# Moving 8 of 31 convolution taps to VectorE, and a token-major LayerNorm pipelined with its projection

## The chip, the cores and the metric

The kernel runs on all eight cores of one Trainium2 chip. Each core computes one of eight prompt sequences (2048 tokens) and 16 of 128 sample sequences (8 tokens each), together T = 2176 tokens in 17 token tiles of 128. No data passes between cores. The metric is the device time of the slowest core, in microseconds (us). A core has five engines with queues of their own: TensorE (PE; its weight loads are shown as PEld), VectorE (DVE), ScalarE (ACT), GpSimd (POOL) and SyncE (SP).

## The reference

One layer of a hybrid decoder. The parts that the change touches are the depthwise convolution of branch B, its LayerNorm and swish, and the projection w_pb:

```python
def layernorm(x, g, b):
    mu = jnp.mean(xf, axis=-1, keepdims=True)
    var = jnp.mean(jnp.square(xf - mu), axis=-1, keepdims=True)
    y = (xf - mu) * lax.rsqrt(var + EPS)
    return (y * g + b).astype(x.dtype)
...
    glu = ga * jax.nn.sigmoid(gb)
    cv, new_buf = causal_depthwise_conv(glu, conv_buf, conv_w, conv_b)   # 31 taps per channel
    bb = jax.nn.silu(layernorm(cv, ln_c_g, ln_c_b)) @ w_pb + b_pb
    merged = jax.nn.sigmoid(g_a) * a + jax.nn.sigmoid(g_b) * bb
    return merged @ w_o, new_buf, chunk_v
```

Before it stand the modulation, a norm, the input projection (6 x 1024 columns) and the spatial gating of branch A; after it the output projection w_o, a second norm, a SwiGLU FFN (2816 wide) and a final norm. D_MODEL and W_B are 1024, that is 8 channel chunks of 128.

## The kernel before

All operations are recorded by `Rec.op` in program order with the keys of what they read and write; `emit` (L133) then issues each engine's instructions in that order and inserts a semaphore wait wherever an operation depends on an earlier one. Only PE on PE is left out (L163), so two VectorE instructions that depend on each other are separated by a wait too. Engines take their instructions strictly in the recorded order. The helpers `mm`, `tp`, `act`, `tt_`, `ts_`, `stt` and `cp` (L295 to L324) record one instruction each, so most rows of the trace bear a helper's line. PSUM has eight banks of 512 f32 columns: `next_bank` (L344) rotates over banks 0 to 3 for projections and convolution, banks 4 to 7 (`PS[2]`, `PS[3]`) are for transposes and statistics.

Activations are feature-major: CV and GP hold channels on partitions and tokens along the row, so a projection (`proj_fm_gen`, L525) takes a weight block as stationary and 512 token columns as moving operand. `ST512` (L287) cuts the tokens into four stretches of 512 and one of 128; a projection makes 8 units (output chunks) for each, of 8 matmuls, and hands each to an eviction function.

The convolution (L739 to L758): for each channel chunk c, VectorE builds `DG[c % 2]`, 31 diagonal matrices, with one tensor_tensor (L742). For each stretch 31 matmuls, one for each tap, with the shifted window of GP (prompt) or GS (samples) as moving operand, sum into one bank; ACT evicts it to CV with the bias (L757). The two DG buffers let VectorE build the matrix of a later channel while TensorE works on the present one.

LayerNorm and projection (L761 to L804): for each stretch, `ln_stats` squares CV on ACT and sums CV and its square over all channels with a matrix of ones into banks 4 and 5; `ln_apply` makes variance, square root (ACT) and reciprocal (VectorE, 512 wide) and applies them to each chunk with two tensor_tensor, then Silu on ACT back into CV. Then the projection with w_pb follows, whose eviction `evac_m` (L792) is one scalar_tensor_tensor in PSUM and one tensor_tensor into SA. The statistics of the next stretch are recorded ahead of the projection of this one.

Weights go through two slots, `Wb`, filled by DMAs from POOL's queue in recorded order: w_pb (L738), then w_o (L837), then w_ffn_in. `skewed` (L508) runs lists of stages as a software pipeline: at step n it records stage 0 of tile n, stage 1 of tile n-1 and so on. After the projection come `build_gt` (L808) and the output projection; x is loaded again by SP into the scratch region S once this is free.

Of the kernel before, what the change touches and what calls it, by code (L numbers as in the profile page):

```python
# [199 lines left out]
def build(dbg=()):  # L200
# [56 lines left out]
    mv = M.at("mv", [128, 2, 2], F32, o); o += 32  # L257
    epsT = M.at("epsT", [128, 1], F32, o); o += 32
    identb = M.at("identb", [128, 128], BF16, o); o += 256
    o = (o + 255) // 256 * 256  # L260
    CONST_END = o
    WOFF = [o, o + 16384]
# [4 lines left out]
    OFF_D = o; o += 43008  # L267
    OFF_S = o
    SCR_SIZE = (SB_LIMIT - SB_BASE) - OFF_S
    assert SCR_SIZE >= 23296, SCR_SIZE  # L270

    Wb = [M.at(f"W{i}", [128, 8192], BF16, WOFF[i]) for i in range(2)]

# [5 lines left out]
    def bank(i):  # L279
        return PS[i // 2][:, (i % 2) * 512:(i % 2) * 512 + 512]  # L280
# [8 lines left out]
    def tts(t0, w):  # L289
        return range(t0 // 128, (t0 + w + 127) // 128)  # L290
# [4 lines left out]
    def mm(out, lhsT, rhs, start, stop, reads, writes):  # L295
        R.op("pe", lambda e: e.matmul(out, lhsT=lhsT, rhs=rhs, start=start, stop=stop), reads=reads, writes=writes)  # L296
# [4 lines left out]
    def act(out, in_, func, reads, writes, bias=None, scale=None, accum_out=None):  # L301
        kw = {}
        if bias is not None:
            kw["bias"] = bias
        if scale is not None:
            kw["scale"] = scale
        if accum_out is not None:
            kw["accum_out"] = accum_out
        R.op("act", lambda e: e.activation(out=out, in_=in_, func=func, **kw), reads=reads, writes=writes)  # L309

    def tt_(eng, out, in0, in1, op, reads, writes):
        R.op(eng, lambda e: e.tensor_tensor(out=out, in0=in0, in1=in1, op=op), reads=reads, writes=writes)  # L312

    def ts_(eng, out, in0, s1, s2, op0, op1, reads, writes):
        if s2 is None:
            R.op(eng, lambda e: e.tensor_scalar(out=out, in0=in0, scalar1=s1, scalar2=None, op0=op0), reads=reads, writes=writes)
        else:
            R.op(eng, lambda e: e.tensor_scalar(out=out, in0=in0, scalar1=s1, scalar2=s2, op0=op0, op1=op1), reads=reads, writes=writes)

    def stt(out, in0, scalar, in1, op0, op1, reads, writes):  # L320
        R.op("dve", lambda e: e.scalar_tensor_tensor(out=out, in0=in0, scalar=scalar, in1=in1, op0=op0, op1=op1), reads=reads, writes=writes)  # L321

    def cp(eng, out, in_, reads, writes):
        R.op(eng, lambda e: e.tensor_copy(out=out, in_=in_), reads=reads, writes=writes)  # L324
# [10 lines left out]
    def wload(src3, kch, ncols):  # L335
        slot = wstate["n"] % 2
        wstate["n"] += 1
        v = wview(slot, kch, ncols)
        dma("pool", v, src3, [], [("W", slot, 0), ("W", slot, 1)], ("W", slot, 0))
        return slot, v  # L340
# [3 lines left out]
    def next_bank():  # L344
        b = psrot["n"] % 4
        psrot["n"] += 1
        return b
# [11 lines left out]
    R.op("dve", lambda e: e.memset(onesm, 1.0 / 1024.0), writes=[("onesm",)])  # L359
    R.op("dve", lambda e: e.memset(epsT, EPS), writes=[("epsT",)])  # L360
    cp("dve", identb, ident32, [("ident",)], [("identb",)])

    wa3 = w_ada.rearrange("(k p) n -> p k n", p=128)
    ADA = [M.at(f"ADA{i}", [128, KC, 1024], BF16, OFF_D + i * 16384) for i in range(2)]
# [110 lines left out]
    def drain(g):  # L475
        for _ in g:
            pass
# [3 lines left out]
    def newcol():  # L481
        ncnt["n"] += 1
        return ncnt["n"] % 64
# [21 lines left out]
            tt_("dve", tokv(dst_tile, tt), tokv(pt, tt), modv(msh, tt), ALU.add, pk + [("modT", msh)], dst_keys)  # L505
        return sa, sb, sc

    def skewed(stage_lists, pre=None):  # L508
        n = len(stage_lists[0])
        nt = len(stage_lists)  # L510
        for step in range(nt + n - 1):
            for si in range(n):
                t = step - si
                if 0 <= t < nt:
                    if si == 0 and pre is not None:
                        pre(t)
                    stage_lists[t][si]()
            yield
# [3 lines left out]
    def hkey(k, tt):  # L522
        return ("A", tt)

    def proj_fm_gen(slot, wv, kch, in_buf, in_key, njc, evac, sts=ST512):  # L525
        for j in range(njc):
            for (t0, w) in sts:
                b = next_bank()
                pb = bank(b)[:, 0:w]
                for k in range(kch):  # L530
                    rk = [("W", slot, 0), ("W", slot, 1)] + [in_key(k, tt) for tt in tts(t0, w)]
                    mm(pb, wv[:, k, j * 128:(j + 1) * 128], in_buf[:, k, t0:t0 + w], k == 0, k == kch - 1, rk, [("ps", b)])
                evac(j, t0, w, pb, ("ps", b))
                yield
# [201 lines left out]
    CV = M.at("CV", [128, KC, T], BF16, OFF_A)  # L736
    DG = [M.at(f"DG{i}", [128, 31, 128], BF16, OFF_S + i * 7936) for i in range(2)]
    slot_pb, wv_pb = wload(w_pb.rearrange("(k p) n -> p k n", p=128), KC, 1024)  # L738
    for c in range(KC):  # L739
        dg = DG[c % 2]  # L740
        kd = ("S", "dg", c % 2)
        tt_("dve", dg, identb.unsqueeze(1).to_broadcast([128, 31, 128]),  # L742
            vecT[:, c, R_CW:R_CW + 31].unsqueeze(2).to_broadcast([128, 31, 128]), ALU.mult, [("identb",), ("vecT",)], [kd])
        for (t0, w) in ST512:
            b = next_bank()
            pb = bank(b)[:, 0:w]
            if t0 < 2048:
                rk = [kd] + [("D", c, tt) for tt in range(max(0, (t0 - 30) // 128), (t0 + w - 1) // 128 + 1)]
                if t0 == 0:
                    rk.append(("D", "hist"))  # L750
                for k in range(31):
                    mm(pb, dg[:, k, :], GP[:, c, t0 + k:t0 + k + w], k == 0, k == 30, rk, [("ps", b)])
            else:
                rk = [kd, ("D", c, 16)] + [("D", "gsh", g) for g in range(4)]
                for k in range(31):
                    mm(pb, dg[:, k, :], GS[:, c, :, k:k + 8], k == 0, k == 30, rk, [("ps", b)])
            act(CV[:, c, t0:t0 + w], pb, AF.Identity, [("ps", b), ("vecT",)], [("A", c, tt) for tt in tts(t0, w)],  # L757
                bias=vecT[:, c, R_CB:R_CB + 1])  # L758
    dump("CV", CV, [128, KC, T], [("A", j, tt) for j in range(KC) for tt in range(NTT)])

    R.fence("S")  # L761
    SQ = [M.at(f"SQ{i}", [128, 512], BF16, OFF_S + i * 1024) for i in range(2)]
    MSQ = M.at("MSQ", [128, 512], F32, OFF_S + 2048)
    VAR = M.at("VAR", [128, 512], F32, OFF_S + 4096)
    RS = M.at("RS", [128, 512], F32, OFF_S + 6144)
    TMP = [M.at(f"TMP{i}", [128, 512], F32, OFF_S + 8192 + i * 2048) for i in range(2)]

    def ln_stats(t0, w):
        tk = list(tts(t0, w))
        for c in range(KC):  # L770
            ak = [("A", c, tt) for tt in tk]
            act(SQ[c % 2][:, 0:w], CV[:, c, t0:t0 + w], AF.Square, ak, [("S", "sq", c % 2)])
            mm(bank(4)[:, 0:w], onesm, CV[:, c, t0:t0 + w], c == 0, c == KC - 1, ak + [("onesm",)], [("ps", 4)])
            mm(bank(5)[:, 0:w], onesm, SQ[c % 2][:, 0:w], c == 0, c == KC - 1, [("S", "sq", c % 2), ("onesm",)], [("ps", 5)])

    def ln_apply(t0, w):
        tk = list(tts(t0, w))
        act(MSQ[:, 0:w], bank(4)[:, 0:w], AF.Square, [("ps", 4)], [("S", "msq")])
        tt_("dve", VAR[:, 0:w], bank(5)[:, 0:w], MSQ[:, 0:w], ALU.subtract, [("ps", 5), ("S", "msq")], [("S", "var")])
        act(VAR[:, 0:w], VAR[:, 0:w], AF.Sqrt, [("S", "var"), ("epsT",)], [("S", "var")], bias=epsT[:, 0:1], scale=1.0)  # L780
        R.op("dve", (lambda o2, i2: (lambda e: e.reciprocal(out=o2, in_=i2)))(RS[:, 0:w], VAR[:, 0:w]), reads=[("S", "var")], writes=[("S", "rs")])  # L781
        stt(bank(7)[:, 0:w], bank(4)[:, 0:w], -1.0, RS[:, 0:w], ALU.mult, ALU.mult, [("ps", 4), ("S", "rs")], [("ps", 7)])
        cp("dve", bank(6)[:, 0:w], RS[:, 0:w], [("S", "rs")], [("ps", 6)])
        for c in range(KC):
            ak = [("A", c, tt) for tt in tk]
            tm = TMP[c % 2][:, 0:w]
            kt = ("S", "tmp", c % 2)
            tt_("dve", tm, CV[:, c, t0:t0 + w], bank(6)[:, 0:w], ALU.mult, ak + [("ps", 6)], [kt])
            tt_("dve", tm, tm, bank(7)[:, 0:w], ALU.add, [kt, ("ps", 7)], [kt])
            act(CV[:, c, t0:t0 + w], tm, AF.Silu, [kt, ("vecT",)], ak, bias=vecT[:, c, R_LCB:R_LCB + 1], scale=vecT[:, c, R_LCG:R_LCG + 1])  # L790

    def evac_m(j, t0, w, pb, bk):  # L792
        kb = [("B", j, tt) for tt in tts(t0, w)]
# [2 lines left out]
        tt_("dve", SA[:, j, t0:t0 + w], pb, SA[:, j, t0:t0 + w], ALU.add, [bk] + kb, kb)  # L796

    ckey = lambda k, tt: ("A", k, tt)
    ln_stats(*ST512[0])
    for si, (t0, w) in enumerate(ST512):  # L800
        ln_apply(t0, w)
        if si + 1 < len(ST512):
            ln_stats(*ST512[si + 1])
        drain(proj_fm_gen(slot_pb, wv_pb, KC, CV, ckey, 8, evac_m, sts=[(t0, w)]))  # L804
    dump("S", CV, [128, KC, T], [("A", j, tt) for j in range(KC) for tt in range(NTT)])
    dump("M", SA, [128, KC, T], [("B", j, tt) for j in range(KC) for tt in range(NTT)])

# [170 lines left out]
```

How the kernel before makes its waits and increments, by code:

```python
    def emit(self):  # L133
# [33 lines left out]
                if waits.get(s, (0, 0))[1] < v:  # L167
                    waits[s] = (s, v)
            for i in o.deps_dma:
                s = dsem[ops[i].dma_key]
                v = ops[i].sem_val
                if waits.get(s, (0, 0))[1] < v:
                    waits[s] = (s, v)
            for s, v in waits.values():
                kk = (o.eng, s.num if hasattr(s, "num") else id(s))
                if waited.get(kk, 0) < v:
                    e.wait_ge(s, v)
                    waited[kk] = v
            ins = o.fn(e)
            if o.dma_key is not None:
                ins.then_inc(dsem[o.dma_key], 16)
            elif o.needs_inc:
                ins.then_inc(esem[o.eng], 1)
        return len(ops), len(dsem) + len(esem)
```

## Time and profile before

| | us |
|---|---|
| median of the runs (2; 1733.99 to 1737.06) | 1735.53 |
| the profiled execution | 1748.1 |
| its span on the slowest core (core 1) | 1747.1 |
| spans of the eight cores | 1728.6 to 1747.1 |
| convolution, 697.00 to 928.96 | 231.96 |
| LayerNorm and projection, 928.96 to 1123.48 | 194.52 |

All rows are of the profiled execution's slowest core. The time of an execution is its span and 1.0 us around it. The convolution is taken from its first matmul to the end of its last eviction, the next stage from there to the end of the last eviction of the projection.

### The profile page before, as it was taken

How to read it: one execution, taken by the hardware profiler on the slowest of the kernel's cores; microseconds unless marked ns; L12 is line 12 of the kernel's file. 1: busy time of each engine (PE TensorE's matmuls, PEld its weight loads, DVE VectorE, ACT ScalarE, POOL GpSimd, SP SyncE). 2: the span in 40 equal slices, each digit the busy share in tenths (PEclk: the TensorE clock that was granted, in tenths of full speed). 3: DMA queues.
4: the chain of work that ended last, by engine and by line, in shares of the span. 5: the costliest groups of instructions: out<-in, count | busy, mean ns of one | idle time of the engine just before them, and what ended most of it. 6: DMA issues, size and time to landing. Idle time of an engine off the chain costs nothing.

```text
span 1747.1 us, 21910 instructions; the slowest of 8 cores (1728.6 to 1747.1 us)
## 1 busy us (share of the span) xinstructions
PE 1482.8 (85%) x8608; PEld 786.8 (45%) x8608; DVE 616.6 (35%) x895; ACT 435.5 (25%) x675; POOL 50.0 (3%) x59
## 2 busy tenths in 40 slices
PE   0349998999999899999994444688999999899995
PEld 0234334444544454454541112344555588344584
DVE  0255663310320431011103666686222264322234
ACT  0255662023013014111114332150111331211102
POOL 1100000000000000000000000000000000000000
PEclk9999997568999899999997677798999999999997
DMA  9960003900330331200000000345335346565452
GB/s 161 201 162 6 1 1 71 147 23 0 49 49 15 57 59 39 49 1 0 1 1 1 0 1 1 71 120 114 58 49 73 45 57 125 118 93 72 58 77 97
DMA packets 72965, 101.43 MB, mean 58 GB/s; under 512 B 1980, under 2 KB 49596, under 8 KB 72833
## 3 DMA queue, kind: packets, MB, share of 16 engines
q0 software_dynamic: 63248, 66.07, 25.9%
q1 hardware_dynamic: 9617, 33.97, 5.8%
q8 instruction: 70, 1.15, 0.3%
q14 instruction: 30, 0.25, 0.0%
HBM read 155.48 MB, written 12.05 MB: 96 GB/s over the span
## 4 chain that ended last, share of the span: by engine, by line
PE 78%; DVE 8%; DMA 6%; ACT 4%; issue 4%; SPq 0%; DVEq 0%; ACTq 0%; POOL 0%; POOLq 0%
PE ps L296 76%; DMA xin<-xc 3%; DVE ps L312 2%; DVE TMP L312 2%; DMA A<-w_s 2%; ACT sqj L309 2%; PE ps L299 1%; ACT L309 1%; DVE RS L781 1%; DVE X L312 1%; DMA CA<-cache 1%; DVE h2T L312 1%; ACT xn L309 1%; DVE ps L321 0%; ACT CV L309 0%
## 5 line engine op out<-in xcount | busy, mean ns | idle before, releaser
L296 PE MATMUL ps<-h2T,W 128*128 128x512 bf16 (+1 forms) x1760 | 329.1, 350 | 7.5 <-DVE X L312 7.5
L296 PE MATMUL ps<-hT,W 128*128 128x512 bf16 (+1 forms) x1600 | 316.4, 362 | 4.2 <-ACT U L309 4.2
L296 PEld LDWEIGHTS ps<-h2T,W 128*128 128x128 bf16 x1760 | 158.2, 98 | 178.2 <-issue 15.4
L296 PEld LDWEIGHTS ps<-hT,W 128*128 128x128 bf16 x1600 | 147.3, 101 | 173.3 <-issue 59.9
L296 PE MATMUL ps<-GP,DG 128*128 128x512 bf16 x992 | 215.8, 378 | 0.0
L296 PE MATMUL ps<-W,ACTB 128*128 128x256 bf16 x1496 | 165.3, 273 | 1.6 <-DVE X L312 1.6
L312 DVE TENSOR_TENSOR ACTB<-ps,SG 128x512 bf16<-128x512 f32 (+1 forms) x110 | 67.1, 611 | 252.1 <-PE ps L296 242.8
L296 PEld LDWEIGHTS ps<-W,ACTB 128*128 128x128 bf16 x1496 | 146.2, 98 | 19.1 <-issue 2.1
L296 PEld LDWEIGHTS ps<-GP,DG 128*128 128x128 bf16 x992 | 95.9, 97 | 116.4
L309 ACT ACT_TABLE_LOAD x53 | 68.0, 1283 | 268.3 <-PE ps L296 128.8
L309 ACT ACTIVATE U<-ps,vecT 128x512 bf16<-128x512 f32 (+1 forms) x120 | 71.8, 622 | 221.6 <-PE ps L296 221.3
L309 ACT ACTIVATE SG<-ps 128x512 f32<-128x512 f32 (+1 forms) x110 | 58.5, 533 | 255.1 <-PE ps L296 255.1
L312 DVE TENSOR_TENSOR DG<-identb,vecT 128x3968 bf16<-128x3968 bf16 x8 | 34.2, 4291 | 200.8 <-PE ps L296 179.6
L309 ACT ACTIVATE sqj<-X 128x1024 bf16<-128x1024 f32 x34 | 35.8, 1053 | 177.3 <-DVE X L312 159.3
L312 DVE TENSOR_TENSOR ps<-ps,GT 128x256 f32<-128x256 f32 (+1 forms) x85 | 50.1, 589 | 77.5 <-PE ps L296 77.5
L299 PE MATMUL ps<-ident,xn 128*128 128x128 f32 x136 | 32.7, 422 | 51.5 <-ACT xn L309 49.7
L309 ACT ACTIVATE CV<-ps,vecT 128x512 bf16<-128x512 f32 (+1 forms) x40 | 24.9, 623 | 206.2 <-PE ps L296 206.2
L296 PE MATMUL ps<-CV,W 128*128 128x512 bf16 (+1 forms) x320 | 65.1, 368 | 11.0 <-ACT CV L309 11.0
L296 PE MATMUL ps<-SQ,onesm 128*128 128x512 bf16 (+1 forms) x40 | 18.2, 460 | 58.0 <-ACT SQ L309 57.4
L296 PE MATMUL ps<-W,hT 128*128 128x512 bf16 x272 | 64.4, 380 | 0.8 <-ACT vr L309 0.8
L296 PE MATMUL ps<-W,SA 128*128 128x512 bf16 x272 | 61.4, 383 | 1.1 <-DVE X L312 1.1
L296 PE MATMUL ps<-U,W 128*128 128x512 bf16 (+1 forms) x320 | 60.7, 353 | 0.0
(121 smaller groups left out, 1202.9 us busy)
## 6 DMA issues: line engine op xcount, KB each, us to landing
W<-w_ffn_in POOLq DMA_DIRECT2D x20, 1024.0 KB, 14.3
xin<-xc SPq DMA_DIRECT2D x34, 512.0 KB, 4.1
ADA<-w_ada POOLq DMA_DIRECT2D x6, 2048.0 KB, 36.0
W<-w_in POOLq DMA_DIRECT2D x6, 2048.0 KB, 29.9
W<-w_ffn_out POOLq DMA_DIRECT2D x8, 1408.0 KB, 12.5
y<-X SPq DMA_DIRECT2D x17, 512.0 KB, 3.1
W<-w_pa POOLq DMA_DIRECT2D x1, 2048.0 KB, 50.9
W<-w_pb POOLq DMA_DIRECT2D x1, 2048.0 KB, 25.9
```

The costliest lines, as they stand in the source:

```text
L296: R.op("pe", lambda e: e.matmul(out, lhsT=lhsT, rhs=rhs, start=start, stop=stop), reads=reads, writes=writes)
L299: R.op("pe", lambda e: e.transpose(out, in_, ident32[0:nrows, 0:nrows]), reads=list(reads) + [("ident",)], writes=writes)
L309: R.op("act", lambda e: e.activation(out=out, in_=in_, func=func, **kw), reads=reads, writes=writes)
L312: R.op(eng, lambda e: e.tensor_tensor(out=out, in0=in0, in1=in1, op=op), reads=reads, writes=writes)
L781: R.op("dve", (lambda o2, i2: (lambda e: e.reciprocal(out=o2, in_=i2)))(RS[:, 0:w], VAR[:, 0:w]), reads=[("S", "var")], writes=[("S", "rs")])
```

## The change

In the convolution, TensorE keeps taps 0 to 22; taps 23 to 30 are added to the finished bank by VectorE, each with one scalar_tensor_tensor that multiplies the shifted window by the tap's weight column and adds the bank, in place. DG is built as before, in the same place.

The LayerNorm works on one token tile at a time: transposition to token-major by matmuls with the identity (`sa`), statistics with bn_stats along the row and the reciprocal root as a power of -0.5 on POOL (`sb`), normalisation and transposition back (`sc`), Silu into CV (`sd`). The four stages run skewed, the oldest tile first within a step (`reverse`), and after each step two units of the projection are recorded if a stretch of 512 tokens is ready.

```diff
-    assert SCR_SIZE >= 23296, SCR_SIZE
+    negh = M.at("negh", [128, 1], F32, o); o += 32
+    assert SCR_SIZE >= 22528, SCR_SIZE
+    R.op("dve", lambda e: e.memset(negh, -0.5), writes=[("negh",)])
...
-    def skewed(stage_lists, pre=None):
+    def skewed(stage_lists, pre=None, reverse=False):
...
-            for si in range(n):
+            for si in (range(n - 1, -1, -1) if reverse else range(n)):
...
+    NPE = 23
     for c in range(KC):
...
-                for k in range(31):
-                    mm(pb, dg[:, k, :], GP[:, c, t0 + k:t0 + k + w], k == 0, k == 30, rk, [("ps", b)])
+                for k in range(NPE):
+                    mm(pb, dg[:, k, :], GP[:, c, t0 + k:t0 + k + w], k == 0, k == NPE - 1, rk, [("ps", b)])
+                for k in range(NPE, 31):
+                    stt(pb, GP[:, c, t0 + k:t0 + k + w], vecT[:, c, R_CW + k:R_CW + k + 1], pb, ALU.mult, ALU.add,
+                        rk[1:] + [("ps", b), ("vecT",)], [("ps", b)])
...
-                for k in range(31):
-                    mm(pb, dg[:, k, :], GS[:, c, :, k:k + 8], k == 0, k == 30, rk, [("ps", b)])
+                for k in range(NPE):
+                    mm(pb, dg[:, k, :], GS[:, c, :, k:k + 8], k == 0, k == NPE - 1, rk, [("ps", b)])
+                pb3 = pb.rearrange("p (q b) -> p q b", b=8)
+                for k in range(NPE, 31):
+                    stt(pb3, GS[:, c, :, k:k + 8], vecT[:, c, R_CW + k:R_CW + k + 1], pb3, ALU.mult, ALU.add,
+                        rk[1:] + [("ps", b), ("vecT",)], [("ps", b)])
...
-    def ln_stats(t0, w):
...
-    def ln_apply(t0, w):
...
+    NF = [M.at(f"NF{i}", [128, D], F32, OFF_S + i * 4096) for i in range(2)]
+    VEPS = M.at("veps", [128, 32], F32, OFF_S + 8192)
+
+    def ln_stages(tt):
+        pa = PS[2]
...
+        pc = PS[3].rearrange("p (c t) -> p c t", c=KC)
...
+        nf = NF[tt % 2]
...
+        def sa():
+            for c in range(KC):
+                mm(pa3[:, c, :], CV[:, c, tt * 128:(tt + 1) * 128], identb, True, True, [("A", c, tt), ("identb",)], [ka[c // 4]])
+            act(nf, pa, AF.Identity, ka, [knf])
+
+        def sb():
+            for h in range(2):
+                R.op("dve", (lambda o2, i2: (lambda e: e.bn_stats(out=o2, in_=i2)))(st6[:, tt % 2, h, :], nf[:, h * 512:(h + 1) * 512]),
+                     reads=[knf], writes=[("st6", tt % 2, h)])
+            R.op("dve", (lambda o2, i2: (lambda e: e.bn_aggr(out=o2, in_=i2)))(mv[:, tt % 2, :], st6[:, tt % 2, :, :].rearrange("p h s -> p (h s)")),
+                 reads=[("st6", tt % 2, 0), ("st6", tt % 2, 1)], writes=[("mv", tt % 2)])
+            ts_("dve", VEPS[:, tt:tt + 1], mv[:, tt % 2, 1:2], EPS, None, ALU.add, None, [("mv", tt % 2)], [("S", "veps", tt)])
+            tt_("pool", rstd[:, col:col + 1], VEPS[:, tt:tt + 1], negh, ALU.pow, [("S", "veps", tt), ("negh",)], [("rstd", col)])
+
+        def sc():
+            ts_("dve", nf, nf, mv[:, tt % 2, 0:1], rstd[:, col:col + 1], ALU.subtract, ALU.mult, [knf, ("mv", tt % 2), ("rstd", col)], [knf])
+            for c in range(KC):
+                tp(pc[:, c, :], nf[:, c * 128:(c + 1) * 128], 128, [knf], [kc_[c // 4]])
+
+        def sd():
+            for c in range(KC):
+                act(CV[:, c, tt * 128:(tt + 1) * 128], pc[:, c, :], AF.Silu, [kc_[c // 4], ("vecT",)], [("A", c, tt)],
+                    bias=vecT[:, c, R_LCB:R_LCB + 1], scale=vecT[:, c, R_LCG:R_LCG + 1])
+        return sa, sb, sc, sd
...
-    ln_stats(*ST512[0])
-    for si, (t0, w) in enumerate(ST512):
-        ln_apply(t0, w)
-        if si + 1 < len(ST512):
-            ln_stats(*ST512[si + 1])
-        drain(proj_fm_gen(slot_pb, wv_pb, KC, CV, ckey, 8, evac_m, sts=[(t0, w)]))
+    lng = skewed([ln_stages(tt) for tt in range(NTT)], reverse=True)
+    pend = []
+    done_st = 0
+    for step in range(NTT + 3):
+        next(lng, None)
+        ndone = step - 3 + 1
+        while done_st < len(ST512) and ndone * 128 >= ST512[done_st][0] + ST512[done_st][1]:
+            pend.append(proj_fm_gen(slot_pb, wv_pb, KC, CV, ckey, 8, evac_m, sts=[ST512[done_st]]))
+            done_st += 1
+        for _ in range(2):
+            while pend:
+                try:
+                    next(pend[0])
+                    break
+                except StopIteration:
+                    pend.pop(0)
+    for g_ in pend:
+        drain(g_)
```

`proj_fm_gen` also gets an argument `banks`, which no call sets.

## Rows read from the trace of the kernel before

**Rows 1.** The page: busy time by engine, and the chain that ended last
```profile
PE 1482.8 (85%) x8608; PEld 786.8 (45%) x8608; DVE 616.6 (35%) x895; ACT 435.5 (25%) x675; POOL 50.0 (3%) x59
...
PE 78%; DVE 8%; DMA 6%; ACT 4%; issue 4%; SPq 0%; DVEq 0%; ACTq 0%; POOL 0%; POOLq 0%
```

**Rows 2.** Stretch, length, busy us of PE, PEld, DVE, ACT, POOL; then granted clock
```profile
697.00:928.96 231.96, 231.71 (x1246) 113.07 (x1243) 25.75 (x6) 25.79 (x42) 0.87 (x1) 1.00 0.06 10
928.96:1123.48 194.52, 90.66 (x399) 38.99 (x399) 120.31 (x180) 69.04 (x100) 0.07 (x1) 0.71 0.02 9
```

**Rows 3.** Timeline of one convolution channel: start, us, instruction, count
```profile
726.00 26.98 PE L296 MATMUL ps<-GP,DG 128*128 128x512 bf16 x124
...
726.27 4.29 DVE L312 TENSOR_TENSOR DG<-identb,vecT 128x3968 bf16<-128x3968 bf16 x1 [56.52 <-PE ps L296]
...
752.82 2.25 PE L296 MATMUL ps<-GS,DG 128*128 128x128 bf16 x31
```

**Rows 4.** Waits in the convolution: total, times, longest us
```profile
DVE DG L312 <- PE ps L296: 179.6, 6, 56.5
```

**Rows 5.** VectorE's groups by shape over the span: busy us, mean ns
```profile
L321 DVE SCALAR_TENSOR_TENSOR ps<-ps,vecT,U 128x512 f32<-128x512 f32 x32 | 24.3, 758 | 40.7 <-PE ps L296 40.7
L595 DVE BATCH_NORM_STATS2 st<-vr 128x6 f32<-128x512 f32 x34 | 21.7, 681 | 1.6 <-ACT vr L309 1.6
L318 DVE TENSOR_SCALAR vr<-vr,mv,rstd 128x1024 f32<-128x1024 f32 x17 | 13.5, 796 | 0.0
L321 DVE SCALAR_TENSOR_TENSOR ps<-ps,vecT,U 128x128 f32<-128x128 f32 x8 | 2.9, 358 | 1.8 <-PE ps L296 1.2
```

**Rows 6.** Timeline of VectorE in the projection and LayerNorm: pairs of neighbours
```profile
1008.15 0.76 DVE L321 SCALAR_TENSOR_TENSOR ps<-ps,vecT,U 128x512 f32<-128x512 f32 x1 [9.73 <-PE ps L296]
1009.01 0.69 DVE L312 TENSOR_TENSOR SA<-ps,SA 128x512 bf16<-128x512 f32 x1
...
1021.10 0.69 DVE L312 TENSOR_TENSOR SA<-ps,SA 128x512 bf16<-128x512 f32 x1
1021.71 0.68 DVE L312 TENSOR_TENSOR VAR<-ps,MSQ 128x512 f32<-128x512 f32 x1
...
1028.05 0.70 DVE L321 SCALAR_TENSOR_TENSOR ps<-ps,RS 128x512 f32<-128x512 f32 x1
...
1029.45 0.69 DVE L312 TENSOR_TENSOR TMP<-CV,ps 128x512 f32<-128x512 bf16 x1
1030.24 0.69 DVE L312 TENSOR_TENSOR TMP<-TMP,ps 128x512 f32<-128x512 f32 x1
```

**Rows 7.** Timeline of TensorE at a restart after idling
```profile
1000.04 0.58 PE L296 MATMUL ps<-SQ,onesm 128*128 128x512 bf16 x1 [14.14 <-ACT SQ L309]
...
1000.43 0.63 PE L296 MATMUL ps<-CV,onesm 128*128 128x512 bf16 x1
...
1005.94 0.38 PE L296 MATMUL ps<-SQ,onesm 128*128 128x512 bf16 x1
```

**Rows 8.** ACT's groups by shape over the span: busy us, mean ns
```profile
L309 ACT ACTIVATE vr<-ps 128x1024 f32<-128x1024 f32 x17 | 17.4, 1025 | 33.7 <-PE ps L296 20.9 <-DVE nB L312 5.5 <-DVE st L595 4.7
L309 ACT ACTIVATE CV<-TMP,vecT 128x128 bf16<-128x128 f32 x8 | 3.8, 491 | 1.4 <-DVE TMP L312 1.1
```

**Rows 9.** Timeline of TensorE: transposes in two stages, small projection matmuls
```profile
102.98 1.94 PE L299 MATMUL ps<-ident,xn 128*128 128x128 f32 x8 [6.30 <-ACT xn L309]
...
1116.55 5.91 PE L296 MATMUL ps<-CV,W 128*128 128x128 bf16 x57 [0.33 <-ACT CV L309]
...
1154.03 1.06 PE L299 MATMUL ps<-ident,xnb 128*128 128x128 f32 x8 [1.33 <-ACT xnb L309]
```

**Rows 10.** POOL's groups; the w_o load: count, KB, us to landing
```profile
L438 POOL TENSOR_SCALAR_AFFINE_SELECT WTf<-WTf 128x512 f32<-128x512 f32 x1 | 1.1, 1085 | 6.0 <-DVE WTf L324 6.0
L428 POOL MEMSET Rm<- 8x128 f32 x1 | 0.2, 194 | 0.0
...
W<-w_o POOLq DMA_DIRECT2D x1, 2048.0 KB, 15.7
```

More of the change, by code:

```diff
@@ L523, in hkey, with proj_fm_gen @@
         return ("A", tt)
-    def proj_fm_gen(slot, wv, kch, in_buf, in_key, njc, evac, sts=ST512):
+    brot = {"n": 0}
+    def proj_fm_gen(slot, wv, kch, in_buf, in_key, njc, evac, sts=ST512, banks=None):
         for j in range(njc):
             for (t0, w) in sts:
-                b = next_bank()
+                if banks is None:
+                    b = next_bank()
+                else:
+                    b = banks[brot["n"] % len(banks)]
+                    brot["n"] += 1
                 pb = bank(b)[:, 0:w]
@@ L761, in build @@
     R.fence("S")
[L762 to L766, printed above, removed]
-    def ln_stats(t0, w):
[L769 to L774, printed above, removed]
@@ L776, in ln_apply @@
-    def ln_apply(t0, w):
[L777 to L790, printed above, removed]
@@ new lines, in build @@
+    NF = [M.at(f"NF{i}", [128, D], F32, OFF_S + i * 4096) for i in range(2)]
+    VEPS = M.at("veps", [128, 32], F32, OFF_S + 8192)
+    def ln_stages(tt):
+        pa = PS[2]
+        pa3 = pa.rearrange("p (c t) -> p c t", c=KC)
+        ka = [("ps", 4), ("ps", 5)]
+        pc = PS[3].rearrange("p (c t) -> p c t", c=KC)
+        kc_ = [("ps", 6), ("ps", 7)]
+        nf = NF[tt % 2]
+        knf = ("S", "nf", tt % 2)
+        col = newcol()
+        def sa():
[19 more added lines that the diff above has]
+        return sa, sb, sc, sd
```

## Prediction, made before the changed kernel ran

> **What bounds the kernel now.** I read the page first, then the busy time by stretch, then single instructions. The page [rows 1] shows TensorE busy for 85% of the span and 78% of the last chain on it, while VectorE is busy for 35%; to move multiplications from the first to the second looks like a gain. A mean over stages says little of the two stages that are changed, so I cut them out [rows 2]. They answer differently. In the convolution (231.96 us) TensorE is busy throughout, at full clock, and VectorE for 25.75 us. In the LayerNorm with its projection (194.52 us) TensorE is busy for 90.66 us only, at a mean clock of 0.71, and VectorE for 120.31: the engines take turns. The first is bound by TensorE, the second by a serial order.
>
> The timeline of one channel [rows 3] gives the convolution's terms: 124 matmuls of 512 columns in 26.98 us (0.2175 us each) and 31 of 128 columns in 2.25, so 28.9 us a channel. VectorE builds the next but one channel's diagonal matrix in 4.29 us and then waits: 179.6 us in six waits for TensorE [rows 4]. That idle time is what the change means to use.
>
> **The convolution after the change.** TensorE keeps 23 of 31 taps. A 512-column tile takes 23 x 0.2175 = 5.0 us, the small tile 1.7, a channel 21.7 us. VectorE gets 8 taps for each of 40 tiles: 256 instructions of 128x512 and 64 of 128x128, each reading and writing the PSUM bank. The trace has this instruction with the tensors the other way round (PSUM first, bf16 second, a column of vecT as scalar): 758 ns, and 358 ns for 128 columns [rows 5].
>
> The duration isn't the price. Each tap reads what the tap before wrote, and the recorder puts a semaphore wait between two VectorE instructions that depend on each other. What that does is seen in pairs [rows 6]: the scalar_tensor_tensor at 1008.15 lasts 0.76 and its dependent starts at 1009.01, 0.86 later; 1029.45 to 1030.24 is 0.79 for 0.69. Independent neighbours start before the first has ended: 1021.10 to 1021.71 is 0.61 for 0.69. So a dependent step costs its duration plus 0.10 us, an independent one its duration less about 0.09. A tile of 512 costs 7 x 0.86 + 0.67 = 6.7 us, the small tile 8 x 0.46 = 3.7, less about 0.1; a channel 4 x 6.7 + 3.6 = 30.4 us on VectorE, already over the 28.9 that TensorE needed. Bounds of a tap: 0.80 (the 0.70 us scalar_tensor_tensor at 1028.05 with a constant as scalar, plus 0.10) to 0.90 (operands swapped, odd addresses in GP); I take 0.86, the row nearest in form.
>
> The Trainium skill, "VectorE: DVE Perf Modes", section "The DRAIN you can't avoid", says that a semaphore between chained instructions "costs nothing extra". Rows 6 disagree by 0.25 us a pair; by that rule the stage would be the first rival below.
>
> Worse is the order. The diagonal matrix of channel c+1 is recorded after the last tap of channel c, and VectorE runs in order. Now it waits for nothing there, being early; afterwards 30.4 us of taps stand before it, and TensorE, done with channel c after 22 us, can't start c+1 until it is built. Then VectorE in turn waits for TensorE's first tile. So matrix, first tile and taps follow one another: 4.3 + 0.1 (hand-over) + first tile + 0.2 + 30.4. TensorE has then stood still for some 18 us. After 14 us of idling the matmuls at 1000.04 and 1000.43 are 0.39 apart and last 0.6 us, and only the one at 1005.94 lasts 0.38 [rows 7]: until then the pace is about half; two other restarts of this stage need 3.4 and 5.0 us to get back. Half of 3.4 to 5.9 us is lost, 1.7 to 2.9; I take 2.3, so the first tile is 7.3 us (5.0 with no loss, 9.9 if the whole tile is at half speed). A channel: 42.3 us. Channel 0 starts warm, its matrix ready: 5.0 + 0.2 + 30.4 = 35.6. Sum: 35.6 + 7 x 42.3 + 0.6 for the last eviction = 332.3, against 231.96: **+100 us**. The bounds of a tap give -15 and +10, those of the restart -16 and +18.
>
> **LayerNorm and projection after.** Removed: the ones-matmuls, squares, the reciprocal of 3.35 us, ten table loads, 80 TMP operations. Added for each of 17 token tiles: 8 matmuls with the identity and an ACT eviction of 128x1024 (1.03 us, [rows 8]); two bn_stats (0.68 each), their aggregation, one tiny add and a pow on POOL; a normalising tensor_scalar of 0.80 [rows 5]; 8 transposes; 8 Silu of 128x128 (0.49 each alone, about 0.4 in a row, so 3.2 us).
>
> TensorE per step: transposes 1.0 (1.06 us at full clock, 1.94 at half, [rows 9]), identity matmuls 0.85 (57 matmuls of that form in 5.91 us), two projection units of 8 x 0.2175 = 1.75 each: 5.3 us. ACT has 4.3, VectorE about 6. But they don't run side by side, for the step is a ring. Transposes come first on TensorE and wait for the tensor_scalar; that stands on VectorE behind both evictions of the step before, and the second of these waits for the last projection matmul. From that matmul to the transposes: 0.24 + 0.86 + 0.61 (its two eviction instructions) + 0.80 + 0.13 = 2.6 us in which TensorE stands. A step is 2.6 + 5.3 = 7.9 us. Behind the waiting tensor_scalar stand bn_stats and evictions, which TensorE needs only later.
>
> Until step 6 there is no projection. There the ring is 8 Silu, half the transposes, the identity matmuls and the eviction to nf (about 6.3 us), after a start of 8.6 us through all stages; the first unit can begin 31 us in, and step 6 ends at 38 with its restart. Then 11 x 7.9 = 87, step 18 without identity matmuls 7.0, six units that run through (10.5), eight small units at 0.88 (7.0), the last eviction 0.9: 150 us against 194.5, **-44 us**. Bounds: a step at 5.3 (TensorE never stands) -32; at half clock 12.3, +55.
>
> The pow's price is shown nowhere; POOL's nearest rows are a memset of 0.2 and an affine_select of 1.1 us [rows 10]. I take 0.5. In steps with projection two evictions cover it; in five early steps it isn't covered, so 1.1 would cost 3 us, and 0.2 give back 1.5. Behind the pows POOL now holds the load of w_o, issued before at 697.86. It is free after the pow of step 17, some 32 us before its first use, and landed in 15.7 us: hidden, and without that cover no more than 16 us. The next loads wait for the projection's slot as before, and SP's x loads for the scratch region, which comes free earlier. Identity follows Sigmoid and Sqrt in the trace with no table load, so I charge none; two a step (1.28 us each) would leave ACT at 6.9, under 7.9, and add some 13 us early. The new constant and DVE memset cost nothing that lasts. The rest of the kernel is untouched.
>
> **Sum.** 100 - 44 = +56. The profiled execution took 1748.1 us (span 1747.1, 1.0 around it), so it would become 1804; it is 12.6 above the median of the runs, 1735.5, and the terms aren't taken to differ there. Forecast **1792 us**.
>
> **Rivals.**
> 1. *Chained taps overlap (not slower).* One price decides: the tap's start-to-start. For it speak the independent pairs at 0.61; against it each dependent pair of rows 6. At 0.61 and 0.21 a channel is 4.3 + 0.1 + 7.3 + 0.2 + 21.2 = 33.1, the stage 259, +27; with -44 the kernel takes 1719. The total turns from loss to gain where a tap falls below some 0.68 us (56 us over 320 taps is 0.175 each).
> 2. *The projection steps run at half clock.* The gap of 2.6 in 7.9 us recurs. For it: mean clock 0.71 in this stage today, and transposes at half pace where TensorE does little else (102.98). Against: the output projection keeps its pace with gaps of 0.5 to 1.3 us between transposes and 16 matmuls (1154.03). A step would be 12.3; 1792 + 55 = 1847 us. The Trainium skill, "TensorE: Matmul & The Clock Gate", Part 4, says that a transpose "doesn't count as PE-busy the same way"; the two rows of transposes fit that, and it speaks for this rival.
> 3. *The ring isn't closed and TensorE sets the steps, with taps at 0.80.* 1792 - 32 - 15 = 1745: no change.
>
> **How the numbers follow.** Forecast 0.66 (its own range 1760 to 1825), rival 1 0.07, rival 2 0.17, rival 3 0.10. The range 1750 to 1855 leaves out rival 1, part of rival 3 and the far end of rival 2. About 2% (1701 to 1770) is what can be told from no change here. Rival 1 lies mostly within, with a few chances under 1701; of the forecast some lies under 1770: faster 0.04, same 0.14, slower 0.82.
>
> **What would show it.** In the profile after: the convolution near 330 us with VectorE busy for over 80% of it and TensorE near 170; taps of 0.76 at starts 0.86 apart; between channels matrix, then matmuls at half pace, then taps, with TensorE idle 18 us a channel. In the LayerNorm steps of about 8 us with one gap before the transposes. Wrong if taps start under 0.7 us apart, if the matrix is built while taps run, or if projection steps keep 0.43 us a matmul.

## The result, and the profile after

The changed kernel is slower: 1.0371 times the time before (95% interval 1.0325 to 1.0416), 1795 to 1812 us against 1734 to 1750; on 1735.5 the ratio makes some 1800. Forecast were 1792 us, 1.033. In some executions of either kernel cores run longer at a lower clock; the times leave these out, and as the profiled execution is one of them, the rows here are those of core 6 (span 1789.6 us), which was not slowed. On it all behind the two stages takes 624 us as before (mean clock 0.97; core 2 took 656 us at 0.92).

The answer to [rows 2]: busy time by stretch of the changed kernel, convolution first, LayerNorm with projection second; the columns are those of [rows 2].

```profile
680.40:1010.60 330.20, 184.08 (x914) 87.34 (x927) 242.03 (x327) 25.60 (x42) 0.00 (x0) 0.78 0.00 0
1010.60:1165.70 155.10, 102.36 (x576) 59.48 (x584) 90.50 (x166) 66.42 (x154) 11.22 (x20) 0.83 0.11 24
```

The convolution went from 231.96 to 330.2 us, +98 (forecast +100); TensorE, busy throughout before, now has work for 184 of 330 us. The other stage went from 194.52 to 155.1, -39 (forecast -44). The two differences make +59; the ratio, with its interval, makes +56 to +72 of 1735.5.

One channel of the convolution, from the timeline of the changed kernel, stands against [rows 3]:

```profile
715.71 4.28 DVE L313 TENSOR_TENSOR DG<-identb,vecT 128x3968 bf16<-128x3968 bf16 x1
...
720.63 21.23 PE L297 MATMUL ps<-GP,DG 128*128 128x512 bf16 x90 [18.71 <-DVE DG L313]
...
727.05 26.77 DVE L322 SCALAR_TENSOR_TENSOR ps<-GP,vecT,ps 128x512 f32<-128x512 bf16 x32 [7.05 <-PE ps L297]
...
741.70 1.71 PE L297 MATMUL ps<-GS,DG 128*128 128x128 bf16 x23
...
753.73 3.56 DVE L322 SCALAR_TENSOR_TENSOR ps<-GS,vecT,ps 128x128 f32<-128x128 bf16 x8
...
757.19 4.28 DVE L313 TENSOR_TENSOR DG<-identb,vecT 128x3968 bf16<-128x3968 bf16 x1
```

Read the releasers. TensorE stood for 18.71 us and was released by the matrix (DG); VectorE stood for 7.05 us and was released by TensorE's first tile. Matrix, first tile and taps follow one another, and from matrix to matrix it is 41.5 us, and 42.2 on the mean of the six such periods of the stage (forecast 42.3; before 28.9). VectorE's wait for the first tile is 6.8 to 8.5 us, 7.5 on the mean of seven channels. TensorE restarts at a low pace: its granted clock is 0.53 on the mean from 720.6 to 723.6 us (half clock, 0.50, is the lower of its two levels, 1.2 GHz) and 1.00 from there on. The wait that [rows 4] show, VectorE for TensorE, has turned round:

```profile
PE ps L297 <- DVE DG L313: 131.7, 7, 19.1
DVE ps L322 <- PE ps L297: 91.2, 8, 38.6
```

One step of the LayerNorm stage and the start of the next, from its timeline:

```profile
1082.68 0.69 DVE L313 TENSOR_TENSOR SA<-ps,SA 128x512 bf16<-128x512 f32 x1
1083.29 0.80 DVE L319 TENSOR_SCALAR NF<-NF,mv,rstd 128x1024 f32<-128x1024 f32 x1
...
1084.35 1.10 PE L300 MATMUL ps<-ident,NF 128*128 128x128 f32 x8 [2.64 <-DVE NF L319]
...
1085.25 1.05 PE L297 MATMUL ps<-identb,CV 128*128 128x128 bf16 x8
...
1086.10 4.89 PE L297 MATMUL ps<-CV,W 128*128 128x512 bf16 x16
...
1093.63 0.63 PE L300 MATMUL ps<-ident,NF 128*128 128x128 f32 x4 [2.64 <-DVE NF L319]
```

The eviction into SA, the tensor_scalar and the transposes stand in a row, and TensorE's gap of 2.64 us, forecast as 2.6, comes back in every step with projection (once it is 2.99). But this step lasts 9.28 us (1084.35 to 1093.63), the one before it 7.61, and so they take turns. The gap and the transposes still have a granted clock of 1.00; behind the transposes it falls to 0.50, from 1085.25 to 1088.65, so the 8 matmuls with the identity take 1.05 us in place of 0.61 and the 16 projection matmuls 4.89 in place of 3.6. The mean clock of the step is 0.82, that of the one before it 1.00.

### The profile page after: what moved, and what is told of

The parts are those of the page before. It is cut to its first block, busy times and chain, and to the rows that moved or that the text cites. A ratio compares the mean times of both kernels' runs of the same rounds, so it can differ in the third digit from the quotient of the medians.

```text
span 1821.8 us, 22251 instructions; the slowest of 8 cores (1789.6 to 1821.8 us)
## 1 busy us (share of the span) xinstructions
PE 1465.3 (80%) x8480; PEld 787.6 (43%) x8480; DVE 798.6 (44%) x1201; ACT 433.0 (24%) x729; POOL 59.6 (3%) x76
## 4 chain that ended last, share of the span: by engine, by line
PE 66%; DVE 18%; issue 6%; DMA 5%; ACT 4%; DVEq 1%; SPq 0%; POOL 0%; ACTq 0%; POOLq 0%
PE ps L297 63%; DVE ps L322 11%; DMA xin<-xc 3%; PE ps L300 3%; DVE ps L313 2%; DMA A<-w_s 2%; DVE DG L313 2%; ACT sqj L310 2%; DVE X L313 1%; ACT CV L310 1%; DVE NF L319 1%; DMA CA<-cache 1%; DVEq L177 1%; ACT xn L310 1%; DVE h2T L313 0%
## 5 line engine op out<-in xcount | busy, mean ns | idle before, releaser
L297 PE MATMUL ps<-h2T,W 128*128 128x512 bf16 (+1 forms) x1760 | 356.3, 370 | 9.8 <-DVE X L313 8.7
L297 PE MATMUL ps<-hT,W 128*128 128x512 bf16 (+1 forms) x1600 | 302.5, 351 | 4.5 <-ACT U L310 4.5
L297 PE MATMUL ps<-GP,DG 128*128 128x512 bf16 x736 | 175.6, 403 | 129.1 <-DVE DG L313 129.1
L297 PEld LDWEIGHTS ps<-h2T,W 128*128 128x128 bf16 x1760 | 166.6, 103 | 199.4 <-issue 100.5
L322 DVE SCALAR_TENSOR_TENSOR ps<-GP,vecT,ps 128x512 f32<-128x512 bf16 x256 | 190.8, 754 | 112.1 <-PE ps L297 88.1
L297 PEld LDWEIGHTS ps<-GP,DG 128*128 128x128 bf16 x736 | 74.5, 102 | 227.6 <-issue 150.4
L310 ACT ACTIVATE CV<-ps,vecT 128x128 bf16<-128x128 f32 (+1 forms) x176 | 74.2, 508 | 314.3 <-DVE ps L322 305.6
L297 PE MATMUL ps<-CV,W 128*128 128x512 bf16 (+1 forms) x320 | 69.3, 375 | 0.7 <-DVE SA L313 0.5
L300 PE MATMUL ps<-ident,NF 128*128 128x128 f32 x136 | 23.8, 324 | 48.1 <-DVE NF L319 34.6
L489 DVE RECIPROCAL rstd<-rstd 128x1 f32<-128x1 f32 x68 | 11.0, 161 | 110.2 <-ACT rstd L310 110.1
```

Of the source, the lines that this page charges most:

```text
L300: R.op("pe", lambda e: e.transpose(out, in_, ident32[0:nrows, 0:nrows]), reads=list(reads) + [("ident",)], writes=writes)
L489: R.op("dve", lambda e: e.reciprocal(out=rstd[:, col:col + 1], in_=rstd[:, col:col + 1]), reads=[("rstd", col)], writes=[("rstd", col)])
```

## The experiments

All were compared with the kernel before on the same chip; stage lengths are from first and last instruction as above, on core 6.

**1. The LayerNorm alone.** `NPE = 23` becomes 31 taps on TensorE:

```diff
-                for k in range(NPE):
+                for k in range(31):
...
-                for k in range(NPE, 31):
-                    stt(...)
```

> The changed kernel with all 31 taps back on TensorE; the token-major LayerNorm stays. Theory (the change is two independent terms, a loss in the convolution and a gain in the LayerNorm stage): convolution back at 232 us, LayerNorm with projection near 156 as in the changed kernel, total 38 us under the kernel before, ratio 0.978. Rival (the stages are coupled, the LayerNorm gains because TensorE had rested in the convolution before it, or the clock of later stages pays for a denser convolution): LayerNorm stage 165 us or more, ratio 0.985 to 1.0.

Measured: 0.9774 (0.9757 to 0.9792); convolution 231.9, LayerNorm stage 154.3 us.

**2. The convolution alone.** The kernel before with the changed tap loops only.

> The kernel before with only the 8 taps moved to VectorE; LayerNorm as before. Theory (independent terms): convolution 330 us, LayerNorm stage 195, total 98 us over before, ratio 1.056; with the run of the LayerNorm alone the two differences add up to the +60 us of the whole change. Rival (coupled): the sum of the two differences misses +60 by more than 10 us.

Measured: 1.0567 (1.0544 to 1.0589); convolution 330.3, LayerNorm stage 195.6 us. On 1736.2 us the two runs are -39 and +98, together +59, as much as the two stages differ in the whole change: it is a sum of a gain and a loss, and these runs show no coupling.

**3. The matrix earlier.** Diagonal matrix of c+1 ahead of the taps of c:

```diff
-        tt_("dve", dg, identb..., vecT[:, c, R_CW:R_CW + 31]..., [kd])
+        for cn in ([0, 1] if c == 0 else [c + 1] if c + 1 < KC else []):
+            tt_("dve", DG[cn % 2], identb..., vecT[:, cn, R_CW:R_CW + 31]..., [("S", "dg", cn % 2)])
```

> The changed kernel with the diagonal matrix of channel c+1 recorded ahead of the taps of channel c. Theory (the place of the matrix in VectorE's order puts matrix, first tile and taps in series): TensorE works ahead, a channel costs VectorE's own 4.3 + 30.2 = 34.5 us in place of 41.5, convolution 278 us, total 8 us over before, ratio 1.005. Rival (VectorE simply has more work, 242 us busy against TensorE's 232 before, and the order is no matter): convolution stays above 320 us, ratio 1.03 to 1.037.

Measured: 1.0013 (1.0001 to 1.0025); convolution 272.4 us. VectorE does the same instructions; moving one of them by a channel gives back 58 of the 98 us. The waits of this run's convolution show why:

```profile
ACT CV L310 <- DVE ps L322: 246.7, 40, 11.4
PE ps L297 <- ACT CV L310: 55.9, 20, 4.4
DVE ps L322 <- PE ps L297: 30.6, 1, 30.6
```

VectorE waits once, at the start; TensorE waits for banks that ACT has yet to empty, and ACT in turn for VectorE's taps. The engine that was unloaded is no longer the bound: VectorE's 237 us of busy time are, with its gaps.

**4. Taps that don't depend on their neighbour.** As 3, with the taps of two stretches taking turns:

```diff
+            for k in range(NPE, 31):
+                for (pd, srcs, rk2, b) in taps:
+                    stt(pd, srcs[k], vecT[:, c, R_CW + k:R_CW + k + 1], pd, ALU.mult, ALU.add, rk2, [("ps", b)])
```

> As the run with the early matrix, and the taps of two stretches of 512 tokens take turns (tap 23 of stretch 0, tap 23 of stretch 1, tap 24 of stretch 0, ...), so that no tap of these reads what its neighbour wrote. Same taps, same number. Theory (a dependent neighbour costs 0.10 us on top of the duration, an independent one starts before the first has ended): taps start 0.67 us apart in place of 0.86, a channel on VectorE 4.3 + 32 x 0.67 + 3.5 = 29.2 us, convolution about 240 us, total 30 us under before, ratio 0.983. Rival (the skill's rule that the wait between chained instructions costs nothing, the pipe has to empty anyway): pace stays at 0.83, convolution 278, ratio 1.005.

Measured: 0.9794 (0.9779 to 0.981); convolution 234.9 us. From the timelines of run 3 and of this one:

```profile
758.19 17.53 DVE L322 SCALAR_TENSOR_TENSOR ps<-GP,vecT,ps 128x512 f32<-128x512 bf16 x21
```

```profile
748.61 16.55 DVE L322 SCALAR_TENSOR_TENSOR ps<-GP,vecT,ps 128x512 f32<-128x512 bf16 x25
```

21 taps in 17.53 us are 0.835 each, 25 in 16.55 are 0.662. The same instruction is a fifth cheaper in another order. The runs don't tell the dependence from the semaphore wait that comes with it; a tap pays for both together when it needs what the instruction just ahead of it wrote. The Trainium skill ("VectorE: DVE Perf Modes", "The DRAIN you can't avoid") found on eight tensor_copy in a row that a semaphore after each "costs nothing extra". That does not carry over to these taps, where it is 0.17 us each.

**5. TensorE kept busy between channels.** As the changed kernel, with

```diff
+        if c + 1 < KC:
+            for i in range(76):
+                mm(bank(6), identb, GP[:, c, 30:542], True, True, ..., [("ps", 6)])
```

> The changed kernel with 76 matmuls of 512 columns (16.5 us at full pace) into an unused bank after each channel but the last, where TensorE stands still for 18.6 us; their results are not used. Theory (the first tile of a channel is slow because TensorE restarts at half pace after idling): the first tile takes 5.0 us in place of 6.3, convolution 9 us shorter (320), total 51 us over before, ratio 1.030. Rival (the slow first matmuls come from sharing PSUM or SBUF with VectorE): the first tile stays at 6.3, convolution 329 or longer, ratio 1.036 or more.

Measured: 1.0279 (1.0257 to 1.0302); convolution 317.9 us. With 532 matmuls more the kernel is faster than the changed kernel:

```profile
720.36 20.06 PE L297 MATMUL ps<-GP,DG 128*128 128x512 bf16 x92 [1.89 <-DVE DG L313]
725.60 26.76 DVE L322 SCALAR_TENSOR_TENSOR ps<-GP,vecT,ps 128x512 f32<-128x512 bf16 x32 [5.50 <-PE ps L297]
```

VectorE's wait for the first tile fell from 7.05 to 5.50 us in this channel; over all seven it fell from 52.6 to 40.2. The granted clock of this first tile (720.3 to 725.6 us) is 1.00: the slow first tile came from the restart. The stage is 12 us shorter, with 9 expected. Ahead of the last channel the wait is still 7.18 us, at a clock of 0.66 from 960.4 to 963.8, behind a gap of 2.27 us in TensorE's work (1.89 in the channel shown), though the same matmuls ran there; why, no run shows.

**6. The ring opened.** The tensor_scalar as a stage of its own, a step ahead of the transposes; a tile's NF is kept longer for it, in four buffers:

```diff
-    NF = [M.at(f"NF{i}", [128, D], F32, OFF_S + i * 4096) for i in range(2)]
+    NF = [M.at(f"NF{i}", [128, D], F32, OFF_S + i * 4096) for i in range(4)]
...
             ts_("dve", nf, nf, mv[...], rstd[...], ALU.subtract, ALU.mult, ...)
+
+        def sc2():
             for c in range(KC):
                 tp(pc[:, c, :], nf[:, c * 128:(c + 1) * 128], 128, [knf], [kc_[c // 4]])
...
+        return sa, sb, sc, sc2, sd
```

> The changed kernel with the normalising tensor_scalar as a stage of its own, one step ahead of the transposes (four NF buffers, five stages, one more step). Theory (the step is a ring in which TensorE stands 2.6 to 3 us behind two evictions and the tensor_scalar): TensorE no longer waits for the tensor_scalar, a step with projection falls from 7.6 to 9.3 us to about 6.1, VectorE's own work; LayerNorm stage 137 us with one more early step of 6, total 41 us over before, ratio 1.024. Rival (the steps are held by ACT or by the half clock that some of them show): the stage stays at 150 us or more, ratio 1.033 or more.

Measured: 1.0127 (1.0109 to 1.0146); LayerNorm stage 116.7 us, 20 less than expected. TensorE's wait for the tensor_scalar over the stage, the changed kernel first, this run second:

```profile
PE ps L300 <- DVE NF L319: 34.6, 13, 3.0
```

```profile
PE ps L300 <- DVE NF L319: 1.9, 3, 0.9
```

Busy time of 30 us in the middle of the stage, the changed kernel first, this run second:

```profile
1062.00:1092.00 30.00, 20.66 (x107) 10.78 (x106) 17.78 (x31) 14.42 (x36) 1.64 (x3) 0.89 0.00 0
```

```profile
1062.00:1092.00 30.00, 28.63 (x184) 16.62 (x182) 27.70 (x52) 22.47 (x54) 2.75 (x5) 1.00 0.00 1
```

TensorE goes from 20.7 to 28.6 us of 30 and the clock from 0.89 to 1.00. A step lasts 5.2 us: TensorE's own work and 0.23 us of waiting for ACT, not the 6.1 that I had put down to VectorE, which works for 27.7 of the 30 us, 4.8 a step. Over eleven steps that is some 10 of the 20 us. Another 6 I had charged for one more early step; but the first projection matmul starts 33 us into the stage in both kernels.

**7. The gap filled, the ring closed.** As the changed kernel, with ten matmuls ahead of the transposes:

```diff
+            for _ in range(10 if tt >= 4 else 0):
+                mm(bank(6), identb, SB[:, 0, 0:512], True, True, ..., [("ps", 6)])
             for c in range(KC):
                 tp(pc[:, c, :], nf[:, c * 128:(c + 1) * 128], 128, [knf], [kc_[c // 4]])
```

> The changed kernel with ten matmuls of 512 columns (2.2 us at full pace), results not used, ahead of the transposes of each token tile from the fifth on, where TensorE otherwise waits for the tensor_scalar. The ring stays closed. Theory (about every second step with projection takes 9.3 instead of 7.6 us because its matmuls start at half pace after the gap): all steps 7.6 to 7.9 us, LayerNorm stage 145 to 148, total 53 us over before, ratio 1.030. Rival (the long steps have another cause): steps still take turns of 7.6 and 9.3 or longer, stage 155 or more, ratio 1.036 or more.

Measured: 1.0292 (1.0268 to 1.0315); LayerNorm stage 146.3 us.

```profile
1065.38 1.06 PE L300 MATMUL ps<-ident,NF 128*128 128x128 f32 x8 [0.37 <-DVE NF L319]
...
1072.87 1.06 PE L300 MATMUL ps<-ident,NF 128*128 128x128 f32 x8 [0.37 <-DVE NF L319]
...
1080.71 1.06 PE L300 MATMUL ps<-ident,NF 128*128 128x128 f32 x8 [0.72 <-DVE NF L319]
1088.21 1.06 PE L300 MATMUL ps<-ident,NF 128*128 128x128 f32 x8 [0.37 <-DVE NF L319]
```

Steps are 7.5 to 7.8 us, and the granted clock from 1062 to 1092 us is 1.00, where the changed kernel has 0.89; the long steps are gone. So of the 38 us that the open ring gives, about 9 are the half pace and 29 the wait itself.

**8 to 11. Versions that use both engines.** 26 taps on TensorE, matrix early and 26 entries long, ring open:

```diff
-    NPE = 23
+    NPE = 26
```

> 26 taps on TensorE and 5 on VectorE, matrix early and built for 26 taps only, LayerNorm with the separate tensor_scalar. Theory: VectorE needs 3.6 + 4 x 4.1 + 2.2 = 22.2 us a channel and TensorE 24.5, so TensorE is the bound again: convolution 197 us, LayerNorm stage 137, total 93 us under before, ratio 0.946. Rival (VectorE cannot be kept off TensorE's path, since ACT and TensorE need the same banks): convolution 220 or more, ratio 0.96 or more.

Measured: 0.937 (0.9353 to 0.9387), 1626.5 us; convolution 199.2 at clock 1.00, LayerNorm stage 116.4.

The same with `NPE = 25` and taps taking turns:

> 25 taps on TensorE and 6 on VectorE, taking turns between two stretches, otherwise as the run with 26. Theory (independent taps at 0.67): VectorE 3.5 + 24 x 0.67 + 2.6 = 22.2 us a channel, TensorE 23.6: convolution 190 us, total 100 under before, ratio 0.942. Rival (taking turns leaves only two banks ahead, and TensorE waits for them): convolution 205 us or more, ratio 0.95 or more, no better than the run with 26.

Measured: 0.938 (0.9364 to 0.9397); convolution 200.9 us. That is between theory and rival, and a tap fewer on TensorE bought nothing, as the rival had it. TensorE stops seven times for 0.62 to 0.64 us until VectorE is done with a bank, 4.4 us in all; whether the number of banks is the cause, the next run tests.

The same with eight banks:

```diff
-                b = next_bank()
+                b = crot["n"] % 8
+                crot["n"] += 1
```

> As the run with 25 taps taking turns, the convolution's tiles rotating over all eight PSUM banks instead of four. Theory (that run's convolution of 201 us stood above TensorE's 188 because a pair of tiles holds two of four banks until its last tap): TensorE no longer waits, convolution 191 us, ratio 0.932. Rival (VectorE is the bound there, at 0.66 a tap plus its waits for the second tile of a pair): convolution stays near 200, ratio 0.938.

Measured: 0.9335 (0.9308 to 0.9362), 1621.6 us, the fastest; convolution 195.3 us. TensorE runs without a gap for 186.4 us, so with more banks its stops are gone. The last pair of tiles and the small one add 8.9 us on VectorE; the forecast of 191 left 4.6 for that.

No taps on VectorE, ring open (run 1 with run 6):

> All 31 taps on TensorE, LayerNorm with the separate tensor_scalar. Theory (terms add): convolution 232, LayerNorm stage 117, total 77 us under before, ratio 0.956; against the run with 26 taps that leaves 32 us to the taps on VectorE when they are ordered so that nobody waits for them. Rival (the LayerNorm stage at full clock depends on TensorE having rested before): stage 125 or more, ratio 0.961 or more.

Measured: 1658.9 us twice, against 1734.96 to 1737.25: 0.955, without an interval; convolution 231.9, LayerNorm stage 117.2. The taps on VectorE are worth some 37 us (1658.9 against 1621.6) when TensorE doesn't wait for them; the larger share of the gain, 77 us, is the LayerNorm.

## Why the prediction was right, point by point

- *The price of a tap*: 0.86 for a dependent one, 6.7 us a tile. The changed kernel takes 26.77 us for four tiles; the swapped operands and odd addresses cost nothing (754 ns against 758, and no tap over 758). Run 4 shows that the 0.10 us and the lost overlap belong to the dependence and its wait. Rival 1 had the taps 0.61 apart and falls. One reading was off: the 0.25 us a pair set an instruction of 0.76 us against one of 0.69. Like with like, [rows 6] have 0.79 against 0.61, 0.18 us, and runs 3 and 4 give 0.17.
- *The order*: matrix, first tile, taps in series, with TensorE idle for some 18 us a channel (18.7 to 19.1). Run 3 shows it.
- *The restart*: I took 2.3 us a channel. VectorE's wait for the first tile is 7.5 us on the mean, and 5.5 in the channels of run 5 that don't restart: 2.0 us. So the sum of a channel, 42.3 us, was right within 0.1.
- *A sign that failed*: VectorE is busy for 73% of the convolution, not for over 80%, and TensorE for 184 us, not 170. The prediction's own rows said so: 256 x 0.758 + 64 x 0.358 + 7 x 4.29 = 247 of 332 us, 74%, and matmuls at half pace count as busy for longer.
- *The ring of the steps*: the gap of 2.6 us is there (2.64), shown by run 6. The step of 7.9 was the mis-sized term: at full clock it is 7.6, since TensorE's own work is 5.0 us and not 5.3, and in every second step half clock makes it 9.3. Eleven steps took 91.9 us in place of 87. So rival 2, half clock in the projection steps, holds in part; run 7 puts it at 9 us of its 55. The stage came to 155 in place of 150. The 1.94 us of [rows 9], read as half clock, have a granted clock of 1.00 in their profile (102.98 to 104.92); the changed kernel does show 1.94 us at 0.50 (1015.45).
- *The pow on POOL*: 0.55 us (taken 0.5). *The load of w_o behind it*: hidden as reckoned, landed in 18.1 us, and TensorE stood for 0.22 us ahead of a first matmul on it, for no load.
- *Rival 3*, a ring not closed, is what run 6 makes of the kernel, and its stage of 116.7 us is near the 118 that the rival's -32 stands for; in the kernel as changed the ring is closed.
- *How much is luck*: the loss in the convolution was forecast 2 us too large and the gain of the LayerNorm stage 5 us. The two errors work against each other, but both are small beside 100 and 44, so the sum isn't owed to that.

## What to carry to other kernels

The busy share of an idle engine says how much work fits on it, not what its place in the order costs: price moved work by start-to-start times of dependent pairs, and look at what was recorded behind it on its engine and is now late. Before work is taken off a bound engine, look at the instruction that feeds it from the engine that gets the work, and record that one first. In a software pipeline, an instruction that another engine waits for belongs a whole step ahead of that wait.

## What the runs showed that I had not expected

With a gap of 2.64 us ahead of the transposes, every second step falls to half clock behind them and the others keep full clock; with gaps of 0.37 to 0.72 us none falls (run 7). Why they take turns, no run shows. So a wait on TensorE was paid a second time in its clock: 9 of the 38 us that the open ring gave. That the 38 were twice the 18 that I had expected has another reason, the step of 5.2 in place of 6.1 us and an early step that cost nothing (run 6). And 532 useless matmuls took 12 us off the changed kernel's convolution.
